# Contractions over the 8 sample rows get operands of 128 rows, filled up with zeros

## The edit

The tiles that hold 8 sample rows (`v_sam`, `att_s`, `k_rows_s`, `v_new`, `x_rs`, `ptn`, `ptr`) become tiles of 128 partitions. They are set to zero by memsets (three of 128x1024 on GpSimd; on VectorE one of 128x512, two of 128x64 and one of 128x32), the writers fill partitions 0 to 7, and the matmuls that read the whole tile now contract over 128 rows. `ptn` also shrinks: only the part that is read is kept.

```diff
@@ -479,7 +479,7 @@
         v_own = hg_area[:, 0:BO]
         state = hg_area[:, BO:2 * BO].rearrange("p (h n) -> p h n", h=BH)
         ff = hg_area[:, 2 * BO:2 * BO + BN]
-        v_sam = hg_area[0:TB, 2 * BO + BN:3 * BO + BN]
+        v_sam = hg_area[:, 2 * BO + BN:3 * BO + BN]
         qp = hg_area[:, 3 * BO + BN:]
 
         with ExitStack() as scope:
@@ -506,6 +506,7 @@
             x_ready = sem("s1_x_ready")
             lb_exp, lb_sub = sem("s1_lb_exp_ready"), sem("s1_lb_sub")
             k_ready = sem("s1_k_decayed")
+            v_clear = sem("s1_v_sample_clear")
             N_CONST = 6
 
             def part(flat):
@@ -733,6 +734,7 @@
                                        ALU.subtract).then_inc(own_lo, 1)
                     pool.tensor_tensor(xs[:, :, SLO:], xf[:, :, HIST + OWN:], xs[:, :, 0:TB].bitcast(F32),
                                        ALU.subtract).then_inc(xs_ready, 1)
+                    pool.memset(v_sam, 0.0).then_inc(v_clear, 1)
                     lo_upto(pool, "pool", moved["act"])
 
                 @block.sync
@@ -805,7 +807,8 @@
                     ch.link(dve.memset(prod[:, 0:1], 1.0))
                     for h in range(BH):
                         if h == BH // 2:
-                            add_sample_rows(dve, ch, v_sam[:, 0:512], ("v", 0, VT + 1))
+                            dve.wait_ge(v_clear, 1)
+                            add_sample_rows(dve, ch, v_sam[0:TB, 0:512], ("v", 0, VT + 1))
 
                         f = forget[h % 2]
                         for b in range(3):
@@ -819,7 +822,7 @@
                         for a, n in ((h * OWN, OWN), (BO + h * TB, TB)):
                             ch.step(dve.tensor_scalar(ff[:, a:a + n], ff[:, a:a + n], one_lb[:, h:h + 1],
                                                       lb[:, h:h + 1], ALU.mult, ALU.add))
-                    add_sample_rows(dve, ch, v_sam[:, 512:], ("v", 1, VT + 1))
+                    add_sample_rows(dve, ch, v_sam[0:TB, 512:], ("v", 1, VT + 1))
                     ch.wait()
 
 
@@ -829,9 +832,10 @@
         with ExitStack() as scope:
             fts = sb("b_block_decay", (P, ft_at[LEVELS]), F32, scope)
             att = sb("b_att", (P, BH, P), F32, scope)
-            att_s = sb("b_att_sample", (TB, BH, TB), F32, scope)
+            att_s = sb("b_att_sample", (P, BH, TB), F32, scope)
             k_rows = sb("b_k_rows", (P, BO), F32, scope)
-            k_rows_s = sb("b_k_rows_sample", (TB, BO), F32, scope)
+            k_rows_s = sb("b_k_rows_sample", (P, BO), F32, scope)
+            rows_clear = sem("s2_sample_rows_clear")
             s0 = sb("b_sample_state", (P, BH, P), F32, scope)
             level = sb("b_level", (P, LEVELS - 2, P // 2), I32, scope)
             gate_b = sb("b_gate", (P, BH, NEW), F32, scope)
@@ -971,7 +975,8 @@
                         bank = banks.read(act, ("kr", b))
                         banks.free(act.activation(k_rows[:, b * 512:(b + 1) * 512], bank, ACT.Copy), ("kr", b))
                         bank = banks.read(act, ("krs", b))
-                        banks.free(act.activation(k_rows_s[:, b * 512:(b + 1) * 512], bank[0:TB, :], ACT.Copy), ("krs", b))
+                        act.wait_ge(rows_clear, 1)
+                        banks.free(act.activation(k_rows_s[0:TB, b * 512:(b + 1) * 512], bank[0:TB, :], ACT.Copy), ("krs", b))
                     sigmoids("cg")
                     act.wait_ge(lvl, LEVELS + 1)
                     for s, f, name in ((state, f7, ("o", 1)), (s0, f3, "os")):
@@ -989,6 +994,7 @@
 
                 @block.gpsimd
                 def _(pool):
+                    pool.memset(k_rows_s[:, :], 0.0).then_inc(rows_clear, 1)
                     for i, (name, z, at) in enumerate(GATES):
                         pool.wait_ge(sig_ready, 4 * i + 4)
                         for m in range(4):
@@ -1042,10 +1048,10 @@
                         if n <= 3:
                             bank = banks.read(dve, ("ps", n))[0:TB, 0:BH * TB].rearrange("p (h t) -> p h t", t=TB)
                             if n == 0:
-                                ins = dve.tensor_tensor(att_s[:, :, :], bank, ident[0:TB, 0:TB].unsqueeze(1)
+                                ins = dve.tensor_tensor(att_s[0:TB, :, :], bank, ident[0:TB, 0:TB].unsqueeze(1)
                                                         .broadcast_to([TB, BH, TB]), ALU.mult)
                             else:
-                                ins = dve.copy_predicated(att_s[:, :, :], level[0:TB, n - 1:n, 0:TB]
+                                ins = dve.copy_predicated(att_s[0:TB, :, :], level[0:TB, n - 1:n, 0:TB]
                                                           .broadcast_to([TB, BH, TB]), bank)
                             banks.free(ins, ("ps", n))
                         bank = banks.read(dve, ("p", n))
@@ -1075,6 +1081,7 @@
                             banks.freed(dve, ("ps", n))
 
                     dve.tensor_scalar(kr[:, :], ff[:, :], -1.0, 1.0, ALU.mult, ALU.add).then_inc(lvl, 1)
+                    ch.step(dve.memset(att_s[:, :, :], 0.0))
                     ch.link(dve.memset(att[:, :, :], 0.0))
                     dve.wait_ge(level_in, 16)
                     for n in range(LEVELS):
@@ -1139,7 +1146,7 @@
         qg = [put(f"a_q{i}", (P, AH, OWN)) for i in range(2)]
         kc = put("a_k_cached", (P, AH, 2 * P))
         kb = put("a_k", (P, AH, TB + 2 * P))
-        v_new = put("a_v_sample", (TB, GROUP))
+        v_new = put("a_v_sample", (P, GROUP))
         prob_at = put.at
         prob = put("a_prob", (P, CLS, KEYS_W))
         prob_s = put("a_prob_sample", (P, S_W))
@@ -1150,7 +1157,7 @@
         q_at = put.at
         x0 = put("a_x_near", (P, KO, 2, TB + 2 * P), F32R)
         v0 = [put(f"a_v{i}", (P, GROUP)) for i in range(2)]
-        x_rs = put("a_x_rows_sample", (TB, D))
+        x_rs = put("a_x_rows_sample", (P, D))
         put = Place(q_at)
         Q2 = 3
         q2 = [put(f"a_q_keys{i}", (P, 2, GROUP), F32R) for i in range(Q2)]
@@ -1159,13 +1166,13 @@
         put = Place(q_at)
         pt = {g: put(f"a_prob_t{g}", (P, 2, GROUP)) for g in (2, 1, 0)}
         pts = put("a_prob_t_sample", (P, 5, P))
-        ptn = put("a_prob_t_new", (TB, AG, P))
+        ptn = put("a_prob_t_new", (P, AH * TB))
         assert put.at <= q_at + KO * 2 * (TB + 2 * P) * 4
         put = Place(prob_at)
         o_sum = put("a_o_sum", (P, AH, NEW))
         vk = [None] + [put(f"a_v_new{i}", (P, AH, NEW)) for i in (1, 2)]
         u_new = put("a_u_sample", (P, KO, AH * TB))
-        ptr = put("a_prob_t_scaled", (TB, 2, AH * TB))
+        ptr = put("a_prob_t_scaled", (P, 2, AH * TB))
         assert put.at <= prob_at + CLS * KEYS_W * 4
         put = Place(area)
         x_r = put("a_x_rows", (P, 2 * CLS, D))
@@ -1184,6 +1191,7 @@
         masked, rms_ready, rms_root = sem("a_masked"), sem("a_rms_ready"), sem("a_rms_root")
         uh_ready, us_hi, us_ready = sem("a_u_hi_ready"), sem("a_us_hi"), sem("a_us_ready")
         k_out, v_out, kv_out = sem("a_k_out"), sem("a_v_out"), sem("a_new_out")
+        rows_clear = sem("a_sample_rows_clear")
         ptr_ready, vk_ready = sem("a_prob_t_scaled_ready"), sem("a_v_new_ready")
 
         banks.go_round(range(6))
@@ -1391,7 +1399,7 @@
                             mm = pe.matmul(out, vc[:, n, h * P:(h + 1) * P], pts[:, n, q], start=(g == 0 and h == 0),
                                            stop=(n == 4), skip_group_check=True)
                         if g == 0:
-                            pe.matmul(out, v_new[:, h * P:(h + 1) * P], ptn[:, 0, q], start=False, stop=False,
+                            pe.matmul(out, v_new[:, h * P:(h + 1) * P], ptn[:, h * TB:(h + 1) * TB], start=False, stop=False,
                                       skip_group_check=True)
                 steps.mark(mm, "os_a")
                 project(2)
@@ -1434,7 +1442,7 @@
                 act.wait_ge(x_rs_in, 16)
                 for t in range(2 * CLS):
                     ch.link(act.activation(junk, x_r[:, t, :], ACT.Square, accum_out=rms_r[:, t:t + 1]))
-                ch.link(act.activation(junk[0:TB, :], x_rs[:, :], ACT.Square, accum_out=rms_s[0:TB, :]))
+                ch.link(act.activation(junk[0:TB, :], x_rs[0:TB, :], ACT.Square, accum_out=rms_s[0:TB, :]))
                 act.activation(rms_r[:, :], rms_r[:, :], ACT.Sqrt, bias=eps[:, :], scale=1.0 / D)
                 act.activation(rms_s[0:TB, :], rms_s[0:TB, :], ACT.Sqrt, bias=eps[0:TB, :], scale=1.0 / D).then_inc(rms_root, 1)
                 for j in range(CLS + 1):
@@ -1484,6 +1492,7 @@
                 steps.wait(pool, ("ss", 1))
                 steps.wait(pool, ("sc", 1, KO - 1))
                 pool.wait_ge(kv_out, 32)
+                pool.memset(x_rs[:, :], 0.0).then_inc(rows_clear, 1)
                 pool.tensor_copy(x0[:, :, 1, :], xc[:, :, 1, 0:TB + 2 * P].bitcast(F32)).then_inc(x0_ready, 1)
                 lo_upto(pool, "pool", last("av0"))
```

(19 more changed lines are left out.)

## The program it belongs to

```python
# B: recurrent branch, 8 heads, 128x128 state (t, s run over positions)
o = einsum('bhts,bhsv->bhtv', att, v) + einsum('bhtk,bhkv->bhtv', q * exp(A), S)
S = exp(A_last) * S + einsum('bhsk,bhsv->bhkv', k * exp(A_last - A), v)
...
# A: three groups of dilated windows, 4 heads, softmax over cached keys and the 8 new ones
scores = einsum('bthe,btjhe->bthj', q, kg) * e ** -0.5
p = exp(scores - logsumexp(scores))
o = einsum('bthj,btjhe->bthe', p, vg)          # vg: cached values, then the 8 new ones
...
# C: pooling; then the gated merge of A, B and C, the output projection, RMSNorm and residual
```

## The kernel as it stood

| what | value |
|---|---|
| time, runs | 673.31, 718.5, 672.41 us |
| time, median | 673.31 us |
| profiled execution, its own time | 678.05 us |
| its span, slowest core (core 5) | 676.5 us |
| spans of all cores | 669.5 to 676.5 us |
| mean granted TensorE clock by core | 0.914 to 0.926 |
| TensorE matmul busy | 623.5 us (92%) |
| VectorE / ScalarE / GpSimd busy | 210.1 / 165.0 / 79.8 us |
| longest waits of TensorE | 13.8, 10.0, 7.4 us, and 6.5 us in three |

### Profiler output for the unedited kernel

How to read it: one execution, slowest core, us unless ns; L and a number is a source line. 1 busy time by engine, 2 the same in 40 slices (tenths; PEclk the granted TensorE clock), 3 DMA queues, 4 the chain that set the end, 5 groups by cost and what they waited for, 6 DMA issues and landing times. The chain is left out here.

```text
span 676.5 us, 11324 instructions; the slowest of 8 cores (669.5 to 676.5 us)
## 1 busy us (share of the span) xinstructions
PE 623.5 (92%) x4358; PEld 582.7 (86%) x4358; DVE 210.1 (31%) x374; ACT 165.0 (24%) x314; POOL 79.8 (12%) x38
## 2 busy tenths in 40 slices
PE   4783999999999999999999999999299999999994
PEld 4773999887999887899899999996299999999994
DVE  1399435000326000554162212132541232211214
ACT  2262323112123111112322102435841221000002
POOL 0002304102404000000000000230241400000000
PEclk9896999999999999999589998989596899888898
DMA  8974203010303000565099555487350214999800
GB/s 199 257 273 146 74 1 93 1 32 0 97 30 94 1 1 0 178 201 166 29 168 292 164 173 163 157 243 216 123 187 1 79 64 122 325 343 310 293 2 33
DMA packets 35668, 90.14 MB, mean 133 GB/s; under 512 B 5520, under 2 KB 16016, under 8 KB 35488
## 3 DMA queue, kind: packets, MB, share of 16 engines
q1 hardware_dynamic: 35616, 89.42, 43.4%
HBM read 86.07 MB, written 3.34 MB: 132 GB/s over the span
## 5 line engine op out<-in xcount | busy, mean ns | idle before, releaser
L386 PE MATMUL psum<-xf,w_raw 128*128 128x136 f32 (+1 forms) x896 | 117.1, 295 | 3.3 <-PEq L533 2.1
L386 PEld LDWEIGHTS psum<-xf,w_raw 128*128 128x128 f32 x896 | 114.3, 203 | 4.6 <-issue 4.2
L364 POOL TENSOR_TENSOR w_lo<-w_raw,w_hi 128x1024 fp32r<-128x1024 f32 x26 | 67.1, 2591 | 199.6 <-ACT w_hi L355 199.3
L435 PE MATMUL psum<-w_hi,xc 128*128 128x512 f32 x224 | 73.8, 401 | 0.0
L420 PE MATMUL psum<-xc,w_hi 128*128 128x344 f32 x336 | 62.2, 320 | 0.0
L420 PEld LDWEIGHTS psum<-xc,w_hi 128*128 128x128 f32 x336 | 54.4, 188 | 0.2
L435 PEld LDWEIGHTS psum<-w_hi,xc 128*128 128x128 f32 x224 | 42.1, 188 | 9.5
L435 PE MATMUL psum<-w_lo,xc 128*128 128x512 f32 x112 | 44.3, 395 | 0.0
L355 ACT ACTIVATE w_hi<-w_raw 128x1024 fp32r<-128x1024 f32 x32 | 33.0, 1054 | 39.8 <-PE psum L1363 17.8
L1220 PE MATMUL psum<-xc,a_q_keys 128*128 128x256 f32 (+1 forms) x192 | 39.3, 389 | 0.0
L420 PE MATMUL psum<-xc,w_lo 128*128 128x344 f32 x168 | 35.4, 318 | 0.0
(11 more groups left out here) (257 smaller groups left out, 935.5 us busy)
## 6 DMA issues: line engine op xcount, KB each, us to landing
w_raw<-in_weights SPq DMA_DIRECT2D x112, 512.0 KB, 7.0
w_raw_more<-in_weights SPq DMA_DIRECT2D x24, 512.0 KB, 15.6
s_area<-in_x_c SPq DMA_DIRECT2D x4, 1032.0 KB, 13.3
a_x_rows<-in_x_r SPq DMA_DIRECT2D x4, 1024.0 KB, 15.0
a_v_cached<-in_v_cached SPq DMA_DIRECT2D x1, 1280.0 KB, 7.5
a_k_cached<-in_k_cached SPq DMA_DIRECT2D x2, 512.0 KB, 7.8
a_mask<-in_mask_core SPq DMA_DIRECT2D x1, 720.0 KB, 5.8
y_branches<-in_x_o SPq DMA_DIRECT2D x1, 608.0 KB, 4.9
```

What stands on the lines that cost most here:

```text
L364: eng.tensor_tensor(w_lo[:, s, :, :], raw_of(n), w_hi[:, s, :, :].bitcast(F32), ALU.subtract).then_inc(lo_ready[who], 1)
L386: mm = pe.matmul(light_banks[name, m][:, 0:x(k).shape[-1]], raw_of(n)[:, k % 2, m * P:(m + 1) * P], x(k), start=(k == 0), stop=(k == 2 * n ...
L435: mm = pe.matmul(out, x(k)[:, part, :], w_row(w, name, k), start=(k == 0 and w is w_hi and part == 0), stop=(k == KO - 1 and part == 1))
```

## Timing with the edit

New time over old: 0.990, so faster.

| | kernel before | changed kernel |
|---|---|---|
| runs | 673.31, 718.5, 672.41, 672.16, 671.34, 669.38 us | 665.96, 668.45, 696.63, 664.32, 666.29, 667.83 us |
| median | 672.28 us | 667.06 us |
| ratio, the runs of 718.5 and 696.63 us left out | | 0.990, 95% interval 0.987 to 0.993 |
| span of the slowest core, profiled | 676.5 us | 664.4 us |
| matmul busy | 623.5 us | 601.1 us |

The kernel is 1.0% faster by the ratio, and 5.2 us by the medians.

The account below looks back on a forecast made before the run. The prediction took TensorE to bound the kernel where the change acts. It summed 673.3 - 4.0 (clock) + 0.3 (memsets) = 669.6, given as rounded to 669.8 us, with a range from 667.5 to 674.2 us.

Parts of the forecast that it names:

- largest term: Recurrent branch on TensorE: clock back from half speed about 8.0 us of half-speed work earlier, worth 4.0 us.
- two gains were put at nothing: Fall of the clock at 323 us and slow stretch after 514 us: streams of 8 columns stay, nothing expected there.
- A matmul over 128 rows costs no more than one over 8: State sums on TensorE: 8 matmuls took 2.07 us with 8 rows, 2.05 with 128, so added rows cost nothing themselves.
- The clock comes back about 8 us of half-speed work earlier, worth 4.0 us: State sums: with 128 rows the full run of work begins at 327.1 instead of 335.1 us, winning 4.0 us.
- The sample output gains nothing, since it streams 8 columns before and after: Recurrent branch, clock fall at 323 us: it comes with streams of 8 columns, left at 8; nothing expected.
- The attention part gains nothing: Slow stretch after 514 us: it comes with streams of 8 columns, left at 8; nothing expected.
- The gain stays, because projections keep TensorE busy behind it: Behind the recurrent branch: the projections keep TensorE busy, so the 4.0 us gain stays.
- The memsets cost 0.3 us: Small VectorE memsets before the softmax weights are copied: 0.3 us on the path, an estimate; GpSimd's fall where it waits.
- way to a slower kernel: Rows do not count for the clock; memsets on GpSimd and VectorE delay TensorE about 0.9 us each: 675.1 us.

## Review

### Why the prediction was wrong

The forecast was 669.8 us with a range of 667.5 to 674.2 us; the measured median is 667.06 us, 0.4 us below the range. Its largest term was well sized. It missed because two gains were put at nothing; a loss that it also left out hid part of them. That the forecast came so near is partly luck, as these errors run against each other.

**The main cause.** Where a contraction had 8 rows, TensorE now has 128, most of them zeros, and it gets through the recurrent branch faster. From the sample output to the end of the sums of squares it needed 17.6 us before and 11.6 us after (mean of 8 cores each), with the recurrent branch alone changed 10.8 us. Two things make this up. Going from a matmul with 8 rows to one with 128 and back no longer costs time. And the clock comes back from half speed earlier: the half-speed stretch there lasted 14.5 us on average over the 8 cores in a repeat of the kernel before and 5.1 us after. Changed alone, this branch made undisturbed cores (those with a mean granted clock of at least 0.945) 2.9 us faster in all (660.8 to 657.9 us).

**A matmul over 128 rows costs no more than one over 8: right, but it is less than the whole.** 8 state sums at half speed took 2.07 us with 8 rows and 1.91 us with 128. At half clock each change between a group of 8 rows and one of 128 cost 0.30 us more than a change between two groups of 128, on all 24 cores profiled with 8 rows there. The durations of the two groups, 2.05 and 2.07 us, do not show that; the distance between their starts does.

**The clock comes back about 8 us of half-speed work earlier, worth 4.0 us: right in kind and near in size.** State sums and sums of squares went from 11.7 us to 7.5 us, so 4.2 us, in one profile and to 6.9 us, 4.8 us, in another. About 0.9 us of it is the three changes of rows, which leaves 3.3 and 3.9 us for the clock. With the sample output left at 8 rows and only the state sums at 128, the clock also came back within the state sums, and they and the sums of squares took 8.25 us; but undisturbed cores then took 661.4 us (660.0 to 662.6) against 660.8 us. So the one gain that was forecast, by itself, did not show in the time of the kernel.

**The sample output gains nothing, since it streams 8 columns before and after: wrong.** It took 5.90 us and takes 3.9 to 4.1 us. Going to and fro between a matmul with 8 rows and one with 128 took 157 ns for each at full clock, between two of 128 rows 111 ns; with 8 rows put back there alone the 157 ns returned. The clock also falls less often: it fell on 32 of 32 cores profiled with 8 rows in the sample output, and on 18 of 32 with 128. Whether the shorter stretch does that or the rows themselves, the runs do not tell. The forecast compared 8 matmuls of 8 rows in a row with 8 of 128 rows in a row, and from that missed what a change of rows costs between neighbours. The Trainium skill, page "TensorEngine Tiling (Array Packing)", section "Key Properties", says that changing the tiling mode drains the TensorE; that agrees with the 157 against 111 ns, though no run here shows the tiling mode itself.

**The attention part gains nothing: wrong, for the same reason.** Its sums over sample rows and its sample output took 11.95 us before, and 9.8 and 10.4 us in two profiles of the change. Changed alone the part won 2.4 us on TensorE, the second sums over sample rows included. The time of undisturbed cores fell by 1.4 us, with intervals that overlap (658.4 to 660.3 us, before 659.8 to 661.9 us).

**The gain stays, because projections keep TensorE busy behind it: wrong.** TensorE now waits longer for the cached keys ahead of the scores of the sample. From the first query-key products to these scores it took 4.08 us in a repeat of the kernel before and takes 5.8 to 6.0 us; a second half-speed stretch near 360 us, on 4 of 8 cores before, was on 8 and on 5 of 8 after. Asking for the keys ahead of the two masks brought that stretch to 2.18 us, removed all the half-speed stretches near 360 us, and made undisturbed cores 4.3 us faster than the change alone (656.2 to 652.0 us). So what the change gave back was lost behind transfers that the slow clock had partly hidden. Only partly, as the kernel before spent 4.08 us in a stretch that takes 2.18 us with the keys in time; what asking for the keys first is worth there was not measured.

**The memsets cost 0.3 us: nothing of it was found.** The largest one in the attention part takes 0.95 us on GpSimd ahead of the projection of the near keys, and TensorE did not wait there: ahead of its first matmul on the near keys it stood idle on none of the 8 cores in any profile. With the attention part alone changed, the stretch from the sample scores to the near keys took 73.05 us, before 73.04 us.

**The sum.** The forecast's own terms, 673.3 - 4.0 + 0.3, give 669.6 us; the 669.8 us are not a rounding of it. Its way to a slower kernel ended at 675.1 us, above the upper end of its range, 674.2 us. As measured, 6.0 to 6.8 us won in the recurrent branch, 1.8 to 2.4 us in the attention part, and 2 to 4 us given back leave 3.5 us over all runs of undisturbed cores (661.1 to 657.5 us) and 5.2 us in the runs of one chip side by side (661.4 to 656.2 us). The forecast difference was 3.5 us. The measured medians differ by 5.2 us, and the median of before itself came out at 672.28 us with three more runs, 1.0 us below the 673.31 us that the forecast started from; with the range moved down by that 1.0 us the result would have been inside it, with the same steps wrong. The 3.5 us mix runs of more than one chip. Between 3.5 and 5.2 us the runs do not decide: the spans of undisturbed cores of one kernel spread with a standard deviation of 4 to 5 us.

### What to carry to other kernels

Where short contractions alternate with full ones on TensorE, fill their operands with zeros up to 128 rows: it costs a memset off the path, and it won here both pace (111 instead of 157 ns per matmul) and clock. That was seen with 8 rows of float32; other row counts were not run. Read the pace from start to start of neighbours that alternate, as a row of equal matmuls does not show it. Then look at the first transfer that the faster engine reaches: here 4.3 us were to be had by asking for the keys first. A gain on the busiest engine may be given back behind it in full, as with the state sums alone (3.4 us won on TensorE, no gain in the time that could be told).

### What the runs showed of the hardware

State sums of 8 real rows and 120 rows of zeros brought the clock back from half speed on every one of the 26 cores profiled where it had fallen, 0.4 to 2.1 us before the sums of squares began; with 8 rows it came back on none of 24 cores until 2.9 to 6.1 us after they had begun. Filling with zeros was enough for this. Whether the clock follows the active rows, or the pauses of 0.30 us at each change between 8 and 128 rows, which the zeros remove too, is open: no run had matmuls of 8 rows without changes between them.

A fully busy row is no sign of full clock. In the repeat of the kernel before, core 5, TensorE was busy without a gap and half as fast:

```profile
323.00:340.00 17.00, 17.00 (x60) 13.82 (x61) 3.13 (x6) 6.26 (x15) 0.00 (x0) 0.51 0.15 36
```

A clock of 0.81, neither full nor half, held for up to 161 us at a time, and came and went between executions of one kernel. In the profile of the attention part alone it was on cores 6 and 7 only, for 142.5 us each (spans 671.2 and 680.7 us, the others 654.7 to 664.3 us), and in that with the keys first on cores 0 and 1 only, for 138.7 us. The Trainium skill, page "TensorE: Matmul & The Clock Gate", section "Seeing it yourself", gives this level as 13/16, a limit on current, and has it set in for the whole die once three of its cores run dense matmuls. The level agrees with the 0.81 here; that it takes the whole die doesn't, since in these two profiles it was on one pair of cores, and in three others all 8 cores ran dense matmuls without it. The measurement decides here.
